# Dividing twelve gather slots three and nine, in place of five and seven, between two expert tables

**Trace summary.** How to read it: one execution, slowest core, us unless ns; L and a number is a source line. 1 busy time by engine, 2 the same in 40 slices (tenths; PEclk the granted TensorE clock), 3 DMA queues, 4 the chain that set the end, 5 groups by cost and what they waited for, 6 DMA issues and landing times.

```text
span 1439.3 us, 14255 instructions
## 1 busy us (share of the span) xinstructions
PE 1237.8 (86%) x4539; PEld 652.8 (45%) x4539; DVE 861.5 (60%) x1726; ACT 421.1 (29%) x1126; POOL 518.3 (36%) x578
## 2 busy tenths in 40 slices
PE   7999976989877776777698767699999999999997
PEld 2676533645322222222344222275444444899443
DVE  2445577374564565667646657728999552577445
ACT  2213242333443242342333333332212511222000
POOL 1000165555666666666666756600111200000000
PEclk9999998999999999999898999999999999999999
DMA  9896599999999999999999999934343423444440
GB/s 348 306 331 240 203 360 324 401 348 374 361 406 363 346 377 364 369 371 365 353 344 344 387 366 344 376 132 169 128 148 117 161 88 120 173 176 176 175 175 30
DMA packets 130795, 397.32 MB, mean 276 GB/s; under 512 B 10381, under 2 KB 11789, under 8 KB 130464
## 3 DMA queue, kind: packets, MB, share of 16 engines
q0 software_dynamic: 74448, 271.09, 49.9%
q1 hardware_dynamic: 54404, 120.14, 23.0%
q10 hardware_dynamic: 1868, 5.18, 1.0%
HBM read 395.32 MB, written 1.05 MB: 275 GB/s over the span
## 4 chain that ended last, share of the span: by engine, by line
PE 52%; DVE 12%; POOL 11%; issue 10%; DMA 8%; DVEq 3%; another core or an unknown queue 2%; ACT 2%; ACTq 0%; POOLq 0%
PE psum L663 16%; PE psum L975 14%; PE psum L1259 6%; PE psum L1298 6%; POOL gathered L572 5%; POOL gathered L586 5%; DVE work L1759 4%; DMA gathered<-in_peer_v_dram,expert_idx 4%; DVE gathered L2104 3%; DMA gathered<-in_peer_u_dram,expert_idx 3%; DVE work L2393 2%; PE psum L771 1%; DMA weight_ring<-in_w_in_dram 1%; PE psum L690 1%
## 5 line engine op out<-in xcount | busy, mean ns | idle before, releaser
L975 PE MATMUL psum<-gathered,modr 128*128 128x512 f32 x1024 | 513.5, 638 | 169.7 <-issue 71.2
L2104 DVE CUSTOM_DVE_ANT_0 gathered<-gathered,psum 128x1024 f32<-128x1024 f32 x256 | 311.4, 1217 | 203.4 <-DMA gathered<-in_peer_u_dram,expert_idx 184.8
L975 PEld LDWEIGHTS psum<-gathered,modr 128*128 128x128 f32 x1024 | 188.5, 199 | 470.1 <-issue 321.5
L572 POOL DMA_INDIRECT gathered<-in_peer_u_dram,expert_idx x256 | 243.0, 949 | 254.4 <-DVE expert_idx L1767 166.8
L586 POOL DMA_INDIRECT gathered<-in_peer_v_dram,expert_idx x256 | 244.9, 957 | 182.6 <-PE psum L975 73.1
L663 PE MATMUL psum<-weight_ring,featT 128*128 128x512 f32 x384 | 170.5, 597 | 1.7 <-ACT featT L1350 1.7
L1513 ACT ACTIVATE gel<-dots 128x1 f32<-128x1 f32 x256 | 50.9, 199 | 264.6 <-DVEq L2106 132.6
L1759 DVE TENSOR_TENSOR work<-work 128x1088 f32<-128x1088 f32 (+4 forms) x107 | 100.0, 951 | 32.8 <-ACT work L1612 18.1
L663 PEld LDWEIGHTS psum<-weight_ring,featT 128*128 128x128 f32 x384 | 71.1, 190 | 91.1 <-issue 88.9
L663 PEld LDWEIGHTS psum<-featT,weight_ring 128*128 128x128 f32 x768 | 101.7, 193 | 20.8 <-issue 14.7
L663 PE MATMUL psum<-featT,weight_ring 128*128 128x128 f32 (+2 forms) x768 | 108.3, 297 | 3.1 <-ACT featT L1350 1.5
(11 more groups left out here) (365 smaller groups left out, 1375.0 us busy)
## 6 DMA issues: line engine op xcount, KB each, us to landing
weight_ring<-in_w_in_dram SPq DMA_DIRECT2D x13, 2048.0 KB
weight_ring<-in_ada_w_dram SPq DMA_DIRECT2D x10, 2048.0 KB
weight_ring<-in_w_up_dram SPq DMA_DIRECT2D x8, 2048.0 KB
weight_ring<-in_w_down_dram SPq DMA_DIRECT2D x8, 2048.0 KB
weight_ring<-in_peer_wq_dram SPq DMA_DIRECT2D x3, 2048.0 KB
gathered<-in_ada_w_dram SPq DMA_DIRECT2D x2, 2048.0 KB
gathered<-in_w_in_dram SPq DMA_DIRECT2D x2, 2048.0 KB
gathered<-in_peer_u_dram,expert_idx POOLq DMA_INDIRECT x256
```

What stands on the lines that cost most here:

```text
L572: pool.indirect_dma_start(u_rows[:, slot, :], None, T["peer_u"], bass.IndirectOffsetOnAxis(ap=expert_idx[:, r % 2, k:k + 1], axis=0),).the ...
L975: mm = pe.matmul(psum[:, SUM_BANK + half, :], diag[:, e % 8, :], v_rows[:, slot, 512 * half:512 * (half + 1)], start=(e % EXPERTS == 0), s ...
L2104: dve.tensor_tensor_reduce(u_rows[:, slot, :], u_rows[:, slot, :], h2_rows[t], 1.0, 0.0, ALU.mult, ALU.add, dots[:, col:col + 1])
```

**Timings so far.**

| | before |
|---|---|
| median of 3 runs | 1431.93 us (1430.23 to 1440.47) |
| span of the profiled execution | 1439.3 us |
| PE busy over the span | 1237.8 us (86%) |
| DVE busy | 861.5 us (60%) |
| POOL busy | 518.3 us (36%) |
| first and last start of a u gather | 174.2 and 928.7 us |
| last start of a dot | 938.1 us |
| POOL time for one gather, median | 937 ns |
| software DMA queue (the gathers) | 271.09 MB |

**Computes.**

```python
def expert_chunk(args):
    xc, ic, gc = args                                  # 128 tokens at a time
    u = jnp.take(u_tab, ic, axis=0)                    # first table
    a = jnp.einsum('chkd,cd->chk', u, xc)
    wgt = gc * jax.nn.gelu(a)
    vv = jnp.take(v_tab, ic, axis=0)                   # second table
    return jnp.einsum('chk,chkd->cd', wgt, vv)
```

**Modification.** Of the twelve slots three now go to u and nine to v. A u gather of step e therefore waits for the dot of step e-3 instead of e-5, and a v gather for the sum of step e-9 instead of e-7. The total of slots and their place in SBUF stay. Since the v slots now begin two rows lower, the two waits that guard rows still in use by earlier work move from steps 1 and 3 to steps 3 and 5, which are the steps that now use the same rows.

```diff
-NU = 5
-NV = 7
+NU = 3
+NV = 9
@@ gather_v(e)
                 if e >= NV:
                     pool.wait_ge(flag("expert_summed"), e - NV + 1)
-                if e == 1:
+                if e == 3:
                     turn_wait(pool, "m", 1, 0)
-                if e == 3:
+                if e == 5:
                     turn_wait(pool, "ada", 10, 0)
```

**Estimate beforehand.** The prediction took the DMA engines as nearly full in the expert loop and three u slots as leaving no slack: 0.17 us a step over 256 steps adds 44 us, giving 1474 us, range 1428 to 1545 us.

**Outcome.** New time over old: 1.0169, so slower.

| | before (five and seven) | after (three and nine) |
|---|---|---|
| median | 1435.33 us (1430.23 to 1440.47, 4 runs) | 1461.12 us (1458.19 to 1465.86, 4 runs) |
| ratio to before | | 1.0169, 95% interval 1.0127 to 1.0211 |
| span of the profiled execution | 1439.3 us | 1456.5 us |
| last start of a dot | 938.1 us | 954.9 us |

The kernel became 25.8 us slower by the medians. In the profiled executions the span grew by 17.2 us, and the last dot starts 16.8 us later, so what the profile shows of the loss arose in the expert loop.

What follows compares the result with a forecast made beforehand.

Steps and rivals of the forecast that it cites:

- The loop is held by the DMA engines, and what matters is what stops POOL: Expert loop: DMA share 0.96 to 0.97, 2.98 us a step; POOL runs ahead until a slot stops it.
- The change tightens the u ring and loosens the v ring, and the u ring counts: POOL's slot waits: 57.4 us at v against 2.4 us at u before; the change loosens the former, tightens the latter.
- The sum, 0.17 us a step in all 256 steps, 44 us: Expert loop: 0.17 us lost in each of 256 steps, 44 us in all, all on the path.
- the landing time was taken as fixed: U slot held 9.0 us, 7.43 of it from issue to landing; three slots allow 3.0 us a step against 2.98.
- strongest rival: Expert loop: six gathers in flight keep DMA at 0.96, landing time shrinks, time stays 1432 us; within 1%: chance 0.24.
- Uneven times make POOL stop: U slots: uneven landings, such as a 16 us stretch, stop POOL with three slots, and v gathers stop too.
- The v waits mostly vanish, the last v slots are seldom filled, and that gives little: V ring: waits mostly vanish, seventh to ninth slots seldom fill; little gain, as waits were largely DMA back pressure.

**Why the prediction was right in its direction and range, and where its reasoning missed.**

The main cause: the kernel became slower (1461.12 against 1435.33 us) because three u slots are too few. With three, POOL soon has nothing left to issue when VectorE stops between two dots for something else, and since POOL issues u and v gathers in one fixed order, the DMA engines, which set the pace of this loop, run dry. That the u ring carries most of the loss is shown by the kernel with three u slots and the old seven v slots: 1455.79 us, against 1439.86 us for the kernel before timed beside it.

The price of a stop was measured by putting five pauses of 10.2 us into VectorE's queue, between steps 72 and 176, where both kernels run at one rate: they cost 6.4 us with five and seven slots and 32.7 us with three and nine. The kernel's own trace shows such a stop: VectorE waits 10.10 us for scores, POOL 9.92 us for a u slot, and the DMA engines move 96 GB/s in the window of that stop, where the kernel before, with a wait of 7.53 us in the same place, moved 322 GB/s. Over steps 24 to 64, which lost 18.3 us, POOL's waits at the u slots grew from 0.3 to 30.1 us.

Taking the share missing to 0.97 in windows of 5 us from 174 to 934 us, the engines idled 27.8 us before and 40.4 us after. These 12.6 us are most of the 16.8 us by which the last dot is later.

Point by point:

- **The loop is held by the DMA engines, and what matters is what stops POOL.** Right. In the stretch with little other work both kernels have a share of 0.96 to 0.98 and 361 to 372 GB/s. The Trainium skill, DMA: Bandwidth & Descriptors, section Bandwidth, puts the HBM limit of one core at about 358 GB/s and the port ceiling at 435. The means here lie near the first number and above it, and the best window of 10 us before (570 to 580 us) has 415, below the second.
- **The change tightens the u ring and loosens the v ring, and the u ring counts.** Right. With three u slots and seven v slots the kernel lost 0.95%, and with nine v slots it was no faster (1460.02 against 1455.79 us).
- **The sum, 0.17 us a step in all 256 steps, 44 us.** This step failed: 25.8 us were measured, and they were not spread over the steps. (Added to 1431.93 us, 0.17 us a step gives 1475.5 us and not the 1474 that was forecast; it makes no difference here.) Steps 72 to 176 took 298.6 us before and 296.0 us after, while steps 24 to 64 and 176 to 208 lost 18.3 and 10.6 us of the profiled execution.
- **Why it failed: the landing time was taken as fixed.** A u slot was reckoned to be held 9.0 us, from the 7.43 us that one gather took to land with a long queue before it. With a short queue a gather lands sooner. Right after a pause with three u slots, a gather whose issue starts at 478.13 us is used by the dot at 482.49 us, after 4.36 us; with 1.30 us for the dot and 0.30 us for POOL that is 5.96 us, or 1.99 us a step for three slots, well under the 2.98 us of the loop. The prediction named this as its strongest rival, and for the smooth stretches the rival was right. The same page of the skill (DMA: Bandwidth & Descriptors, section Anatomy of one DMA) fits one DMA issued by GpSimd as about 2.0 us plus the bytes over 436 GB/s, which makes an estimate of 3.2 us for 512 KB; the 3.42 us from the end of POOL's issue to the dot come close.
- **Uneven times make POOL stop.** Right in kind, but in the place that could be followed the unevenness that cost was not that of the landings. It was VectorE standing for scores, a wait that both kernels have (7.53 us before, 10.10 us after), and that the forecast did not look for.
- **The v waits mostly vanish, the last v slots are seldom filled, and that gives little.** Half right. The v waits fell only from 114.8 to 66.0 us, so nine slots do fill. That they give little holds: five and five slots were only 0.38% slower than five and seven.

The forecast of 1474 us lies in the right direction and nearer to 1461 than its working deserves: a cost spread over all steps was reckoned, and a cost at a few stops was met.

What is not settled: the second lossy stretch, steps 176 to 208. It lost 10.6 us in one trace of three and nine and 4.3 us in another. The engines run dry there too (a share of 0.54 from 720 to 730 us), but POOL waits 7.27 us at a v slot and 1.2 us in all at u slots, while TensorE, which would free the v slots, waits for ScalarE. Traces of two kernels with five u slots have such a stop of 7.62 and 6.38 us. Why it is missing from the kernel before, and how much of the loss it makes, no run shows. Nor is it settled what the nine v slots add: by step 64 three and seven was 10.3 us behind the kernel before, and three and nine 15.7 and 22.6 us in two traces. Moving the scores of step 32 earlier shortened one wait from about 10 to 4 us and won nothing (1461.14 against 1460.02 us), while other waits of VectorE grew, one from 4.61 to 7.98 us. So no run took a natural stop away and showed the time come back; the price of a stop rests on the pauses.

**What to carry to other kernels.**

In this kernel the slots had to cover the long stops of the engine that empties the ring, and not only the average round trip. Measure a ring by how long the producer can go on when the consumer stands, and look in the consumer's queue for waits on a third engine. When one engine issues two streams in a fixed order, a full ring stops both, and slots given to the other one are idle just then. A pause put into the consumer's queue prices this directly, in two runs.

**What the runs showed of the hardware.**

- An indirect gather of 512 KB took 4.36 us from the start of its issue to its use after the engines had run dry, and 6.33 and 7.43 us from issue to landing with a queue before it (the two on the chain of the kernel before from 600 to 640 us; from 600 to 700 us it moved 369 GB/s).
- The DMA engines kept 398 GB/s in the 10 us window in which VectorE was paused with five u slots, close to the 408 GB/s from 470 to 480 us of the same trace, where the dots run.
